# Decode state updates: outer products by TensorE replaced by broadcast value rows and a GpSimd multiply

## The diff under test

The values of both groups of heads are transposed once in the output projection, into one row for each head and sample (`vrow`), copied out by ScalarE and stored in DRAM by GpSimd. In the down projection GpSimd loads the four value rows of a block back into all 128 partitions (`vb`), multiplies them by the block's key columns in SBUF, and VectorE adds the decayed state from SBUF. The outer products, the key and value splits, the row transposes and VectorE's value blocks are gone. The value loads count on the same semaphores as the state loads.

```diff
+            def load_values(l, u):
+                pool.dma_start(vb[:, u % 2].rearrange("p b e -> p (b e)"), v_tmp[l, u].to_broadcast([P, 4 * P])).then_inc(s[f"dst{u % 2}_loaded"], 16)
+            def keyed(l, u):
+                w, half = u // 2, u % 2
+                pool.wait_ge(s[f"dst{half}_loaded"], 16 * (l * 24 + 8 + 2 * (w + 1)))
+                keys = qkvD[:, w, 4 * half:4 * half + 4] if w < H else rD[:, w, 4 * half:4 * half + 4]
+                nc.gpsimd.tensor_tensor(vb[:, half], vb[:, half], keys.unsqueeze(2).to_broadcast([P, 4, P]), ALU.mult).then_inc(s["keyed"], 1)
...
+                pool.wait_ge(s["vrow_ready"], l + 1)
+                pool.dma_start(v_tmp[l].rearrange("u o (b e) -> (u o b) e", e=P), vrow[:]).then_inc(s["vrow_stored"], 16)
                 pool.wait_ge(s["dr_mm"], (l + 1) * 16)
                 pool.wait_ge(s["w_rest"], l * REST + (Q - 1) * W_STEPS + W_LO05)
                 load_state(l, 0, False)
                 load_state(l, 1, False)
+                pool.wait_ge(s["vrow_stored"], (l + 1) * 16)
+                pool.wait_ge(s["p_done"], (l + 1) * Q * UN)
+                load_values(l, 0)
+                load_values(l, 1)
+                keyed(l, 0)
                 for u in range(16):
+                    if u < 15:
+                        keyed(l, u + 1)
                     store_state(l, u)
                     if u < 14:
+                        load_values(l, u + 2)
                         pool.wait_ge(s[f"dst{u % 2}_stored"], 16 * (l * 8 + u // 2 + 1))
                         load_state(l, u + 2, False)
...
                 out_rows(NC - 1)
+                pe.wait_ge(s["s_ready"], (l + 1) * NC)
+                tr(PS[0:2 * H * NB, 7, 0:P], flat2(du[:]), ident).then_inc(s["row_T"], 1)
                 out_tiles(6, 8, S_OR, T_OR, H)
...
-                        if b == 7:
-                            rows_back()
-                        elif b % 8 == 7 and 3 <= b // 8 < 19:
-                            outer(b // 8 - 3)
...
+                act.wait_ge(s["row_T"], l + 1)
+                if l:
+                    act.wait_ge(s["vrow_stored"], l * 16)
+                A(vrow[:], PS[0:2 * H * NB, 7, 0:P], ACT.Copy).then_inc(s["vrow_ready"], 1)
...
                 def new_state(u):
                     w, half = u // 2, u % 2
-                    dve.wait_ge(s["outer_mm"], l * 16 + u + 1)
-                    dve.wait_ge(s[f"dst{half}_loaded"], 16 * (l * 16 + 8 + w + 1))
+                    dve.wait_ge(s["keyed"], l * 16 + u + 1)
+                    dve.wait_ge(s[f"dst{half}_loaded"], 16 * (l * 24 + 8 + 2 * (w + 1)))
...
                 for i in range(KT * FT // 8 - NW):
                     lo(G0 + S_DN + i + NW)
-                    if i == 2:
-                        dve.wait_ge(s["row_T"], l + 1)
-                        step.go(V.tensor_copy(flat2(krows[:]), PS[0:3 * H * NB, 6, 0:2 * P]))
-                        step(V.tensor_copy(flat2(vrows[:]), PS[0:3 * H * NB, 6, 2 * P:4 * P]))
-                    if 2 <= i < 18:
-                        value_block(i - 2)
```

More of the change, by code:

```diff
@@ L9, in trunk @@
 def trunk(nc, xT, w_slabs, w_ba, w_rows, dt_bias, a_log, conv_hist, state_gdn, state_ret, c_f32, c_rope,
-          c_mask, yT, conv_tail, gdn_prompt, ret_prompt, gdn_sample, ret_sample, a_tmp, x_tmp):
+          c_mask, yT, conv_tail, gdn_prompt, ret_prompt, gdn_sample, ret_sample, a_tmp, x_tmp, v_tmp):
     fp32 = mybir.dt.float32
@@ L79, in trunk @@
     C_GS = C_GEND + H
-    C_E3 = C_GS + H
-    C_E8 = C_E3 + H * NB
+    C_E8 = C_GS + H
     C_MS = C_E8 + 4 * H
@@ L141, in trunk @@
         dn = sb("dn", [P, 2 * H, NB])
-        k3 = sb("k3", [P, 2, 3, H * NB], fp32r)
-        v3 = sb("v3", [P, 2, 3, H * NB], fp32r)
+        vrow = sb("vrow", [2 * H * NB, P])
         drm = sb("drm", [P, 2 * H, NB])
@@ L265, in trunk @@
         ROWS = (UN - 1) * 2 * 4 * HC
[L266 to L269, removed]
+        vb = at("vb", A0, ROWS, [P, 2, 4, P])
+        assert (FT + 2) * HF <= ROWS and ROWS + 8 * P <= XU_N
         PS = ctx.enter_context(nc.psum_tensor("PS", [P, 8, 512], fp32))
@@ L296, in trunk @@
         B_V = (6, 4, 5, 6)
-        vblks = [vblk[:, 0], vblk[:, 1]]
         gp, up = (sqb[:, i].rearrange("p (a n) -> p a n", a=2) for i in range(2))
@@ L395, in trunk @@
             "tile_done half_done out_sums slab_part x_sums norm_sum ba_done bad_done gst_done rtr_mm rod_mm v_T k_T st_mm sd_mm reads_T "
-            "dr_mm dec_mm aT_T kq_mm tO_T y_mm x_mm ks_mm vn_mm qs_mm ds_mm o_mm oT_T dsum_mm row_T outer_mm kk_mm "
+            "dr_mm dec_mm aT_T kq_mm tO_T y_mm x_mm ks_mm vn_mm qs_mm ds_mm o_mm oT_T dsum_mm row_T kk_mm "
             "tile_free0 tile_free1 half_free first_added first_rest zeros_ready lo_split h_ready x_ready sq_added wba_ready raw_ready badiag_ready gate_pre "
@@ L400, in trunk @@
             "catR_done catDR_ready catD_ready dsq_ready dcat_ready decode_read y_ready x_new s_ready o_ready osum_ready "
-            "t_ready on_ready cat_done catX_ready catRX_ready m_ready vblk_ready dst_new act_new act_ready c1_ready "
-            "k3_ready nrR_pre srf_ready second_added "
+            "t_ready on_ready cat_done catX_ready catRX_ready m_ready dst_new act_new act_ready c1_ready "
+            "nrR_pre srf_ready second_added "
+            "vrow_ready vrow_stored keyed "
             "hi_split first_round sq_ready xsq_ready rb_ready xh_ready stats_ready rk_ready oR_ready oRsq_ready gB_ready silu_done xt_ready sqk_ready rO_ready tap_ready "
@@ L751, in third @@
                             pe.wait_ge(s["s_ready"], (l + 1) * NC)
+                            if n:
+                                pe.wait_ge(s["vrow_ready"], l + 1)
                         ins = mm3(3, a, (l * SLABS + n0 + 2) % NW, k, Xh[:, k], Xl[:, k], k == 0, k == KT - 1)
@@ L852, in dec_read @@
                     h, n = (u // 2) % H, u % 8
-                    pe.wait_ge(s[f"dst{u % 2}_loaded"], 16 * (l * 16 + u // 2 + 1))
+                    pe.wait_ge(s[f"dst{u % 2}_loaded"], 16 * (l * 24 + u // 2 + 1))
                     if u == 0:
@@ L1183, in _ @@
                             out_sum(l, i - 2)
[L1186 to L1190, removed]
                 def strassen(q):
@@ L1227, in strassen @@
                         ins.then_inc(s["p_done"], 1)
[L1229 to L1236, removed]
                 first_halves(2, S_GU, T_GU)
@@ L2229, in rest_decode @@
                 def rest_decode():
[L2231 to L2239, removed]
                     dve.wait_ge(s["dcath_ready"], l + 1)
@@ L2376, in new_state @@
                             b = 4 * half + i
-                            ins = V.scalar_tensor_tensor(to[:, i, :], to[:, i, :], adec[:, b, w:w + 1], PS[:, 4 + half, i * P:(i + 1) * P], ALU.mult, ALU.add)
+                            ins = V.scalar_tensor_tensor(to[:, i, :], to[:, i, :], adec[:, b, w:w + 1], vb[:, half, i, :], ALU.mult, ALU.add)
                     else:
-                        ins = V.scalar_tensor_tensor(to.rearrange("p b e -> p (b e)"), to.rearrange("p b e -> p (b e)"), cf[:, C_GS + w - H:C_GS + w - H + 1], PS[:, 4 + half, :], ALU.mult, ALU.add)
+                        ins = V.scalar_tensor_tensor(to.rearrange("p b e -> p (b e)"), to.rearrange("p b e -> p (b e)"), cf[:, C_GS + w - H:C_GS + w - H + 1], vb[:, half].rearrange("p b e -> p (b e)"), ALU.mult, ALU.add)
                     ins.then_inc(s["dst_new"], 1)
@@ L2609, in _constants @@
             np.broadcast_to(gamma[None, :] ** seq, (P, heads)), np.broadcast_to(gamma[None, :], (P, heads)),
-            np.tile(np.eye(heads * nb), (4, 1))[:P], *(np.tile(np.eye(2 * heads), (P, 1))[:P] * (i[:, None] // (P // 2) == a) for a in range(2))]
+            *(np.tile(np.eye(2 * heads), (P, 1))[:P] * (i[:, None] // (P // 2) == a) for a in range(2))]
     second = np.stack([(i >> k) & 1 for k in range(4, 7)], 1)
@@ L2703 @@
         args.append(nc.dram_tensor(f"out_{name}", shape, mybir.dt.float32, kind="ExternalOutput").ap())
-    for name, shape in (("a_tmp", (depth, 16, 8, 16, 16)), ("x_tmp", (depth, 2, 16, 8, 16, 16))):
+    for name, shape in (("a_tmp", (depth, 16, 8, 16, 16)), ("x_tmp", (depth, 2, 16, 8, 16, 16)), ("v_tmp", (depth, heads * nb // 2, 1, 4 * P))):
         args.append(nc.dram_tensor(name, shape, mybir.dt.float32, kind="Internal").ap())
```

## What the kernel has to compute

```python
S = S * exp(g_last) + k[:, None] * v_new[None, :]   # gated DeltaNet, 4 heads x 8 samples
S = S * gamma       + k[:, None] * v[None, :]       # retention,      4 heads x 8 samples
```

## Baseline

| measure | before |
|---|---|
| time, median of 3 runs | 1384.89 us (1382.97 to 1385.26) |
| span of the profiled execution | 1381.0 us |
| TensorE (PE) busy | 1361.7 us, 99% |
| VectorE (DVE) busy | 1039.5 us, 75% |
| ScalarE (ACT) busy | 634.9 us, 46% |
| GpSimd (POOL) busy | 100.6 us, 7% |
| software DMA queue (q0) | 25.70 MB, 5.3% of 16 engines |
| share of the last chain: PE, DVE | 88%, 8% |

### One profiled run, no edit

One profiled execution on the slowest core, in us unless ns is written; L12 is line 12 of the kernel. 1 busy time (PEld: TensorE's weight loads), 2 busy tenths in 40 slices (PEclk: granted clock), 3 DMA queues, 4 the chain that ended last, 5 costly groups with the idle time before them and its releaser, 6 DMA issues.

```text
span 1381.0 us, 29088 instructions
## 1 busy us (share of the span) xinstructions
PE 1361.7 (99%) x12172; PEld 1339.7 (97%) x12172; DVE 1039.5 (75%) x1675; ACT 634.9 (46%) x1230; POOL 100.6 (7%) x141
## 2 busy tenths in 40 slices
PE   9999999999999999999999999999999999999997
PEld 8999999999999999999989999999999999999996
DVE  7746896867998898754586558958789989886545
ACT  5235554557544455422442364545575445454221
POOL 0001211000000000011000012110000000000110
PEclk9999999999999999999999999999999999999998
DMA  5322233122323232345413313321222323233542
GB/s 210 112 103 77 73 116 113 32 68 92 104 98 117 96 111 104 121 164 182 131 62 112 115 55 95 108 94 40 75 92 93 123 92 114 101 108 123 174 177 93
DMA packets 67491, 147.46 MB, mean 107 GB/s; under 512 B 20128, under 2 KB 23584, under 8 KB 67360
## 3 DMA queue, kind: packets, MB, share of 16 engines
q1 hardware_dynamic: 59248, 119.37, 25.9%
q0 software_dynamic: 7824, 25.70, 5.3%
q10 hardware_dynamic: 288, 0.52, 0.1%
HBM read 132.79 MB, written 12.78 MB: 105 GB/s over the span
## 4 chain that ended last, share of the span: by engine, by line
PE 88%; DVE 8%; ACT 1%; issue 1%; DMA 1%; SPq 0%; DVEq 0%; ACTq 0%
PE PS L669 48%; PE PS L1224 8%; PE PS L1225 8%; PE PS L1226 8%; PE PS L675 5%; DVE Wl L1871 1%; DVE hT L1909 1%; DVE Xl L1888 1%; DVE mT L1908 1%; PE PS L863 1%; DVE conv L1998 1%; PE PS L1190 1%; PE PS L847 1%; PE PS L835 1%; PE PS L1009 1%
## 5 line engine op out<-in xcount | busy, mean ns | idle before, releaser
L1303 ACT ACTIVATE Wh<-stage 128x1024 fp32r<-128x1024 f32 x143 | 151.1, 1058 | 327.2 <-PE PS L669 300.1
L669 PE MATMUL PS<-Xh,Wh 128*128 128x260 f32 x1376 | 285.3, 288 | 2.3 <-DVE Wl L1933 1.6
L669 PE MATMUL PS<-Xh,Wl 128*128 128x260 f32 x1376 | 277.0, 283 | 0.0
L669 PE MATMUL PS<-Xl,Wh 128*128 128x260 f32 x1376 | 276.5, 282 | 0.0
L1871 DVE TENSOR_TENSOR Wl<-stage,Wh 128x1024 fp32r<-128x1024 f32 x143 | 174.6, 1222 | 105.4 <-ACT Wh L1303 104.6
L669 PEld LDWEIGHTS PS<-Xh,Wh 128*128 128x128 f32 x1376 | 211.4, 189 | 5.6 <-DVE Wl L1933 2.0
L669 PEld LDWEIGHTS PS<-Xh,Wl 128*128 128x128 f32 x1376 | 211.8, 188 | 0.0
L669 PEld LDWEIGHTS PS<-Xl,Wh 128*128 128x128 f32 x1376 | 211.7, 188 | 0.0
L1224 PE MATMUL PS<-XU,hiA 128*128 128x260 f32 x448 | 126.8, 283 | 0.0
L1224 PE MATMUL PS<-XU,hiB 128*128 128x260 f32 x448 | 126.8, 283 | 0.0
L1225 PE MATMUL PS<-XU,hiB 128*128 128x260 f32 x448 | 126.6, 283 | 0.0
(11 more groups left out here) (384 smaller groups left out, 2865.7 us busy)
## 6 DMA issues: line engine op xcount, KB each, us to landing
stage<-w_slabs SPq DMA_DIRECT2D x143, 512.0 KB, 3.3
raw<-w_slabs SPq DMA_DIRECT2D x136, 256.0 KB, 2.7
dst<-state_ret POOLq DMA_DIRECT2D x32, 256.0 KB, 3.3
dst<-state_gdn POOLq DMA_DIRECT2D x32, 256.0 KB, 3.9
out_gdn_sample<-dst POOLq DMA_DIRECT2D x16, 256.0 KB, 2.9
out_ret_sample<-dst POOLq DMA_DIRECT2D x16, 256.0 KB, 3.2
hT<-x_t SPq DMA_DIRECT2D x3, 520.0 KB, 6.5
out_y_t<-hT SPq DMA_DIRECT2D x3, 520.0 KB, 3.1
```

The lines of the kernel that those rows point to most:

```text
L669: ins = mm(pj(slot)[:, a], w[:, ws, pos, :], x[:, a, :], start=first and w is Wh and x is xh, stop=last and w is Wl)
L1303: A(Wh[:, G % NW], stage[:, G % NS], ACT.Copy).then_inc(s["hi_split"], 1)
```

## Timing with the edit

New time over old: 1.0408, so slower.

The changed kernel takes 1440.12 us (1438.91 to 1441.12) beside 1384.15 us for the kernel before in the same runs: a ratio of 1.0408, with a 95% interval of 1.0396 to 1.042. It is 56 us slower. The forecast was 1402 us with a range of 1380 to 1421 us, so the direction was right and the size was not.

What follows compares the result with a forecast made beforehand. TensorE was taken to bound the kernel where the change acts. From 1384.9 us, minus 8 us saved, plus 26 us of stalls (about 13 in each layer), the forecast was 1402 us, range 1380 to 1421 us.

Steps and rivals of the forecast that it cites:

- What is saved on TensorE: Down projection: 32 outer products gone save 7.4 us, six transposes about 1 us, all on the path, about 8 us.
- The serial chain and its path to TensorE: Down projection: GpSimd falls behind 1.9 us a block; VectorE waits ahead of the next low half, which TensorE needs.
- The block's time: GpSimd's loop in the down projection: store wait 2.6, load about 4.0, multiply 1.0, together 7.6 us a block.
- The end of the path: Down projection: about 23 us delay in twelve steps, third block to the one ahead of the last low half.
- The slack: Each layer's down projection: 10 us of delay hidden, 5 by the early third block, 5 by early splits, leaving 13 us.
- The strongest way to the other side: Down projection: landings at 2.6 and 3.3 us, multiply hidden, only TensorE's saving shows: 1377 us; chance of faster 0.17.

## Looking back

### Why the forecast had the direction right and the size wrong

The main cause of the 56 us is the order of GpSimd's loop. It waits for the load of block u + 1 and multiplies it before it stores block u, then waits for that store before it loads block u + 2. Load, multiply and store therefore add up, to 8.68 us a block in the first layer and 8.31 us in the second, against 5.7 us that TensorE needs for a slab. With only the multiply moved behind the issue of the next load, and everything else kept, the kernel took 1376.5 us in place of 1440.1.

**What is saved on TensorE: right.** The prediction put the outer products and transposes that go at about 8 us, by 0.23 us from start to start. With the multiply moved, the kernel is 7.9 us faster than before and TensorE's busy time falls from 1361.7 to 1354.7 us.

**The serial chain and its path to TensorE: right.** The prediction had GpSimd fall behind, VectorE wait for it ahead of the next low half, and TensorE wait for that. The changed kernel shows VectorE waiting 37.5 + 94.2 us for multiplies and TensorE 19.0 + 13.4 us for low halves.

**The block's time: the step that failed first.** It was put at 2.6 + about 4.0 + 1.0 = 7.6 us; it is 8.68 us in the first layer. The load's landing was taken from the kernel before, where no value load stands in front of it. With value loads, state loads land in 4.5 and 4.8 us; with the value loads of all but two blocks left out, in 3.7 and 3.8 us, and a block of the first layer takes 7.64 us, the figure predicted. That kernel takes 1414.8 us, so this term is worth 25 us. The Trainium skill, DMA: Bandwidth & Descriptors, section "Two DMAs through the same engine are not ordered", states that descriptors of one queue of a DMA engine start in order but are pipelined; the later landing of a state load issued about 2 us behind a value load agrees with that.

**The end of the path: the second step that failed.** Even with a 7.64 us block the time is 1414.8 us, not the predicted 1402. The prediction's delay ended at the last low half of a layer. But that is not the last thing that TensorE waits for: VectorE copies the last but one output tile and adds its squares to a sum (`ss`) only behind the update of the last block, and TensorE needs that sum. The end of the first layer in the changed kernel (start us, us):

```profile
695.28 0.39 PE L693 MATMUL PS<-actH,Wh 128*128 128x260 f32 x1 [2.81 <-DVE Wl L1883]
...
697.10 0.42 PE L693 MATMUL PS<-actH,Wl 128*128 128x260 f32 x1
697.32 0.42 PE L693 MATMUL PS<-actH,Wh 128*128 128x260 f32 x1
...
699.91 0.28 PE L693 MATMUL PS<-actL,Wh 128*128 128x260 f32 x1
700.03 0.28 PE L693 MATMUL PS<-actH,Wl 128*128 128x260 f32 x1
704.75 1.23 PE L710 MATMUL PS<-ss,cf 128*128 128x260 f32 x2 [4.44 <-DVE ss L1907]
```

The first and the last of these matmuls in the kernel with the moved multiply, where neither waits:

```profile
670.02 0.28 PE L693 MATMUL PS<-actH,Wh 128*128 128x260 f32 x1
...
673.26 0.60 PE L710 MATMUL PS<-ss,cf 128*128 128x260 f32 x2
```

At the last low half TensorE is 695.28 - 670.02 = 25.3 us late, at the sum 704.75 - 673.26 = 31.5 us. That is 6.2 us more, and in the second layer it is 4.1 us more. With the value loads of all but two blocks left out it is 5.1 and 4.2 us more, some 9 us that the sum of the prediction lacked. Of the 38 us between forecast and measurement, the block's time is 25 us and the end of the path some 9; the rest was not followed up.

**The slack: right.** Hidden delay was put at 10 us a layer, which with twelve steps of the 7.64 us block gave a stall of 13 us. In the kernel with that block, TensorE loses 12.7 us in the first layer and 11.8 us in the second from the first block's store to the last low half. The two parts of 5 us that the estimate was made of were not measured apart.

**The clock: slower matmuls, but hardly a term of their own.** The changed kernel's TensorE idles 42.2 us longer than with the moved multiply, and its same 12134 matmuls are busy 1376.4 - 1354.7 = 21.7 us longer, together the 63.9 us between the two spans. In the first layer the granted clock was 1.00 in the stretch from 640 to 650 us, in which TensorE had waited 2.3 of 10 us, then 0.83, and 0.67 from 680 to 690 us, means of stretches that hold both levels of the clock. In the lines above a matmul at the lower level takes 0.22 us from start to start (697.10 to 697.32), where one at the full clock takes 0.12 (699.91 to 700.03). The Trainium skill, TensorE: Matmul & The Clock Gate, Part 1, states that the array's clock has the two levels 1.2 and 2.4 GHz and follows how busy it has been; the trace agrees, with nearly twice the time for a matmul after the waits. But TensorE still waits 4.44 us behind these slow matmuls, and from its first store to its last multiply of this layer GpSimd waits for its own transfers alone. Up to the sum, faster matmuls would only have met longer waits; this is read from the trace, and no run tried it. Behind the sum they can add to the time: from there to the first state load of the next layer it is 73.3 us (704.75 to 778.08) for 70.9 with the moved multiply, and from the second layer's sum to the end of the span 21.2 for 19.7 us, about 4 of the 63.9 us.

**The strongest way to the other side: did not occur.** It needed landings of 2.6 and 3.3 us and a hidden multiply. Stores did land in 2.4 us, but state loads took 4.5 and 4.8, and the multiply was not hidden: cut to 8 of 128 columns, it took 25 us off the time.

That neither the value traffic nor the multiply is a cause apart from the order is shown by the moved multiply, which keeps both. How the loss would shrink with a third buffer instead was not tried.

### What to carry to other kernels

An engine that both issues transfers and computes runs in one order: add up every wait in one round of its loop and compare the sum with the consumer's period, and issue the next transfer ahead of any computation that waits for an earlier one. Take landing times with the transfers that the change puts in front of them. Follow a delay to the last thing in the stage that waits for it; here that was a sum behind the last low half. Count a delay on the same matmul in both kernels: idle time and slower matmuls are not two costs while another engine sets the pace.

### What was not expected of the hardware

A GpSimd multiply and a VectorE operation that overlap can both be stretched. In the timeline of the changed kernel, from 558 us:

```profile
558.24 1.61 POOL L588 TENSOR_TENSOR vb<-vb,qkvD 128x512 f32<-128x512 f32 x1 [0.38 <-DMA vb<-v_tmp]
...
558.88 1.53 DVE L2456 TENSOR_TENSOR act<-sqb 128x520 f32<-128x520 f32 x1
```

The multiply otherwise takes 1.04 us, and this VectorE operation took 0.70 us before. The Trainium skill, GPSIMD Engine Reference, Key points, states that GpSimd shares its SBUF interfaces with VectorE, and that it contends with VectorE instructions that have two SBUF inputs; the trace agrees here, and it is rare: the median low split took 1.22 us in the changed kernel, as before, with the longest at 2.15 us.
